# Spread values in four buffers, and an earlier place for DeltaNet's decay vectors, their columns and its scaled keys

### What is the reference?

```python
# retention, mLSTM (layer 0) and GLA (layer 1): state of a chunk, decay and weights differ
S = decay * S + einsum('bhsd,bhse->bhde', k * w, v)          # w: gamma powers, w_last, or exp(bl - bc)

# gated DeltaNet (layer 1)
qc, kc = l2norm(qc) * DK ** -0.5, l2norm(kc)                 # after convolution and silu
beta = sigmoid(b_c)
g = -exp(a_log) * softplus(a_c + dt_bias)
gc = cumsum(g)
A = beta * einsum('bhtd,bhsd->bhts', kc, kc) * dec_strict
rhs = [beta * v, beta * exp(gc) * kc]
sol = triangular_solve(A + I, rhs)
S = exp(gl) * S + einsum('bhsd,bhse->bhde', kc * exp(gl - gc), u)
```

### What was edited?

The spread values of retention, mLSTM and GLA get four buffers, one a head; the third and fourth of GLA lie where DeltaNet's and GLA's projections were, so that GpSimd waits for `l_wq` first. mLSTM's decayed values wait for all of retention's state matmuls. The product for GLA's prompt state (`lvp`) is made before the store of DeltaNet's last head. In DeltaNet's loop the third part of the decay vectors and the copy of the columns are made one unit sooner on VectorE, ScalarE's exponentials stand at the end of unit 2 and no longer in unit 3, and the keys are scaled ahead of the weight subtraction of unit 10 and no longer behind it.

```diff
-        vb = [carve(dring, 4480, 1152, SEGS, 128), carve(dring, 0, 1152, SEGS, 128)]
+        vb = [carve(dring, at_, 1152, SEGS, 128) for at_ in (4480, 0, 1152, 2304)]
...
-        lb = [carve(dring, 1280, 1152, SEGS, 128), carve(dring, 2432, 1152, SEGS, 128)]
+        lb = [carve(dring, 1280, 1152, SEGS, 128), carve(dring, 2432, 1152, SEGS, 128), carve(proj, 20 * T, 1152, SEGS, 128), carve(proj, 16 * T, 1152, SEGS, 128)]
...
@@ ScalarE, loop over the units of layer 1 @@
-                if n == 3:
-                    tables(LNEXP)
-                    act.wait_ge(*at("g_gc", 1))
-                    A(GROW[3][:, 0:T], GROW[2][:, 0:T], EXP)
-                    A(GROW[5][:, 0:T], GROW[5][:, 0:T], EXP)
-                    A(GROW[1][:, 0:11], GROW[2][:, T:T + 11], EXP).then_inc(s("g_eg"), 1)
...
                     A(P[:, m, :], ps, f, scale=64 ** -0.5 if m in (16, 17) else 1.0).then_inc(s("q_ev"), 1)
+                if n == 2:
+                    tables(LNEXP)
+                    act.wait_ge(*at("g_gc", 1))
+                    A(GROW[3][:, 0:T], GROW[2][:, 0:T], EXP)
+                    A(GROW[5][:, 0:T], GROW[5][:, 0:T], EXP)
+                    A(GROW[1][:, 0:11], GROW[2][:, T:T + 11], EXP).then_inc(s("g_eg"), 1)
                 if n - 1 in CONVS:
                     conv_out(CONVS.index(n - 1))
...
@@ GpSimd, retention (mLSTM alike) @@
             for h in range(H):
-                if h >= 2:
-                    pool.wait_ge(*at("r_state_pe", h - 1))
-                G.tensor_tensor(vb[h % 2][0:R2], vtok[0:R2, 2, 128 * h:128 * h + 128].unsqueeze(1).to_broadcast([R2, SEGS, 128]),
+                G.tensor_tensor(vb[h][0:R2], vtok[0:R2, 2, 128 * h:128 * h + 128].unsqueeze(1).to_broadcast([R2, SEGS, 128]),
...
             pool.wait_ge(*at("m_tok", 6))
+            pool.wait_ge(*at("r_state_pe", 4))
...
@@ GpSimd, DeltaNet's stores and GLA @@
             for h in range(H):
+                if h == H - 1:
+                    pool.wait_ge(*at("l_tok", 3))
+                    pool.wait_ge(*at("g_state_pe", 4))
+                    G.tensor_tensor(lvp[0:R2], vtl[0:R2, 2, :].rearrange("p (a b) -> p a b", a=4),
+                                    blk[0:R2, 0:1].unsqueeze(2).to_broadcast([R2, 4, 128]), MUL).then_inc(s("l_vb0"), 1)
                 pool.wait_ge(*at("g_stu", h + 1))
...
-            pool.wait_ge(*at("l_tok", 3))
-            last = G.tensor_tensor(lvp[0:R2], vtl[0:R2, 2, :].rearrange("p (a b) -> p a b", a=4),
-                                   blk[0:R2, 0:1].unsqueeze(2).to_broadcast([R2, 4, 128]), MUL)
-            last.then_inc(s("l_vb0"), 1)
+            pool.wait_ge(*at("l_wq", 4))
             for h in range(H):
-                if h >= 2:
-                    pool.wait_ge(*at("l_state_pe", h - 1))
-                G.tensor_tensor(lb[h % 2][0:R2], vtl[0:R2, 2, 128 * h:128 * h + 128].unsqueeze(1).to_broadcast([R2, SEGS, 128]),
+                G.tensor_tensor(lb[h][0:R2], vtl[0:R2, 2, 128 * h:128 * h + 128].unsqueeze(1).to_broadcast([R2, SEGS, 128]),
...
@@ VectorE, loop over the units of layer 1 @@
+                if n == 8:
+                    dve.wait_ge(*at("g_l2r", 1))
+                    link(TT(P[:, 4:8, :], P[:, 4:8, :], sqn, MUL))
+                    TT(kb, P[:, 4:8, :], kb, MUL).then_inc(s("g_kb"), 1)
                 if n + 2 < NU1:
                     unit1_lo(n + 2)
-                if n in (0, 1, 3):
-                    g_rows(n - n // 2)
-                if n == 4:
+                if n < 3:
+                    g_rows(n)
+                if n == 3:
                     dve.wait_ge(*at("g_colpe", 1))
...
-                if n == 8:
-                    dve.wait_ge(*at("g_l2r", 1))
-                    link(TT(P[:, 4:8, :], P[:, 4:8, :], sqn, MUL))
-                    TT(kb, P[:, 4:8, :], kb, MUL).then_inc(s("g_kb"), 1)
```

More of the change, by code:

```diff
@@ L827, in r_state @@
                 pe.wait_ge(*at("r_vb", h + 1))
-                state_mm("r_", h, ktok, vd, vb[h % 2], slice(128 * h, 128 * h + 128), RPAIRS[h], 0)
+                state_mm("r_", h, ktok, vd, vb[h], slice(128 * h, 128 * h + 128), RPAIRS[h], 0)
             def decays(h, bank, free):
@@ L855, in m_state @@
                 pe.wait_ge(*at("m_vb", h + 1))
-                state_mm("m_", h, ktok, vd, vb[h % 2], slice(128 * h, 128 * h + 128), MPAIRS[h], 5)
+                state_mm("m_", h, ktok, vd, vb[h], slice(128 * h, 128 * h + 128), MPAIRS[h], 5)
             pe.wait_ge(*at("xlo", 2))
@@ L1240, in _ @@
                     last = mm(PS[:, b, :], ktl[0:R2, 2, 128 * (h // 2):128 * (h // 2) + 128],
-                              lb[h % 2][0:R2, 1 + 4 * j:5 + 4 * j, :].rearrange("p a b -> p (a b)"), start=True, stop=True)
+                              lb[h][0:R2, 1 + 4 * j:5 + 4 * j, :].rearrange("p a b -> p (a b)"), start=True, stop=True)
                 last.then_inc(s("l_state_pe"), 1)
@@ L1863, in _ @@
             for h in range(H):
-                if h >= 2:
-                    pool.wait_ge(*at("m_state_pe", h - 1))
-                G.tensor_tensor(vb[h % 2][0:R2], vtok[0:R2, 2, 128 * h:128 * h + 128].unsqueeze(1).to_broadcast([R2, SEGS, 128]),
+                G.tensor_tensor(vb[h][0:R2], vtok[0:R2, 2, 128 * h:128 * h + 128].unsqueeze(1).to_broadcast([R2, SEGS, 128]),
                                 wl2[0:R2, h, :].unsqueeze(2).to_broadcast([R2, SEGS, 128]), MUL).then_inc(s("m_vb"), 1)
```

### What did one profiled run look like?

One profiled execution on the slowest core, in us unless ns is written; L12 is line 12 of the kernel. 1 busy time (PEld: TensorE's weight loads), 2 busy tenths in 40 slices (PEclk: granted clock), 3 DMA queues, 4 the chain that ended last, 5 costly groups with the idle time before them and its releaser, 6 DMA issues.

```text
span 1480.2 us, 18628 instructions
## 1 busy us (share of the span) xinstructions
PE 1412.1 (95%) x8026; PEld 1209.5 (82%) x8026; DVE 986.9 (67%) x942; ACT 719.4 (49%) x605; POOL 246.9 (17%) x166
## 2 busy tenths in 40 slices
PE   7999998999999989999988988999999999999997
PEld 6898886799999788998666666888888888888884
DVE  4533476654454566853657557788898879888887
ACT  3434312433333456421213335767786777677771
POOL 0110403000000001000422040000000002366672
PEclk9999998999999988999988988999999999999998
DMA  6432633646443122222044356999999995400003
GB/s 252 152 101 95 228 112 92 213 135 192 148 130 115 39 86 88 90 72 58 11 139 138 152 199 269 362 384 386 377 382 393 384 382 197 156 29 15 15 1 115
DMA packets 80890, 254.81 MB, mean 172 GB/s; under 512 B 11568, under 2 KB 47700, under 8 KB 68008
## 3 DMA queue, kind: packets, MB, share of 16 engines
q1 hardware_dynamic: 66008, 224.53, 41.6%
q0 software_dynamic: 14800, 29.10, 6.2%
HBM read 306.09 MB, written 16.70 MB: 218 GB/s over the span
## 4 chain that ended last, share of the span: by engine, by line
PE 82%; DVE 10%; DMA 3%; ACT 3%; issue 2%; POOL 0%; POOLq 0%; SPq 0%; DVEq 0%; ACTq 0%
PE PS L619 11%; PE PS L621 10%; PE PS L620 10%; PE PS L1325 8%; PE PS L1323 8%; PE PS L1328 8%; PE PS L1346 3%; PE PS L1350 3%; PE PS L1347 3%; PE PS L599 3%; PE PS L1025 2%; PE PS L737 2%; DMA u_raw<-in_w_moe 1%; DVE u_lo L2625 1%; PE PS L743 1%
## 5 line engine op out<-in xcount | busy, mean ns | idle before, releaser
L2625 DVE TENSOR_TENSOR u_lo<-u_raw,u_hi 128x2816 fp32r<-128x2816 f32 x144 | 441.8, 3089 | 102.7 <-ACT u_hi L1759 102.5
L1759 ACT ACTIVATE u_hi<-u_raw 128x2816 fp32r<-128x2816 f32 x144 | 367.8, 2562 | 154.5 <-DMA u_raw<-in_w_moe 110.8
L619 PE MATMUL PS<-x_in_hi,p_hi 128*128 128x304 f32 x480 | 157.7, 328 | 10.6 <-DVE x_in_lo L2005 10.6
L620 PE MATMUL PS<-x_in_lo,p_hi 128*128 128x304 f32 x480 | 148.0, 308 | 0.0
L621 PE MATMUL PS<-x_in_hi,p_lo 128*128 128x304 f32 x480 | 147.9, 308 | 0.0
L1323 PE MATMUL PS<-u_hi,xg_hi 128*128 128x512 f32 x576 | 141.7, 378 | 5.2 <-DVE xg_lo L2707 2.8
L1325 PE MATMUL PS<-u_hi,xg_lo 128*128 128x512 f32 x576 | 142.5, 380 | 0.0
L1328 PE MATMUL PS<-u_lo,xg_hi 128*128 128x512 f32 x576 | 141.1, 377 | 0.0
L619 PE MATMUL PS<-x_out_hi,w_parts 128*128 128x304 f32 x416 | 128.0, 308 | 6.9 <-DVE x_out_lo L2005 6.9
L1951 POOL DMA_INDIRECT u_raw<-in_w_moe,wpick x48 | 117.1, 2439 | 93.9 <-PE PS L1328 59.5
L621 PE MATMUL PS<-x_out_hi,w_parts 128*128 128x304 f32 x416 | 127.2, 306 | 0.0
(11 more groups left out here) (532 smaller groups left out, 2487.4 us busy)
## 6 DMA issues: line engine op xcount, KB each, us to landing
u_raw<-in_w_moe SPq DMA_DIRECT2D x96, 1408.0 KB, 8.3
p_raw<-in_w_first SPq DMA_DIRECT2D x40, 512.0 KB, 3.5
p_raw<-in_w_second SPq DMA_DIRECT2D x28, 512.0 KB, 3.5
dring<-in_ffn_w_down SPq DMA_DIRECT2D x8, 1408.0 KB, 6.9
wring<-in_ffn_w_gate SPq DMA_DIRECT2D x9, 1024.0 KB, 5.5
wring<-in_ffn_w_up SPq DMA_DIRECT2D x9, 1024.0 KB, 8.8
wring<-in_w_out SPq DMA_DIRECT2D x2, 2048.0 KB, 7.7
o_rows<-zT POOLq DMA_DIRECT2D x6, 512.0 KB, 6.1
```

Source lines behind the costliest of these rows:

```text
L619: mm(out, w[0], x[0], start=start, stop=False)
L620: mm(out, w[0], x[1], start=False, stop=False)
L1759: A(uhi[n % HIS][:], uraw[n % RAW][:], COPY).then_inc(s("u_hi"), 1)
L2625: TT(ulo[n % RAW][:], uraw[n % RAW][:], uhi[n % HIS][:].bitcast(F32), SUB).then_inc(s("u_lo"), 1)
```

### How long did it take before?

| | us |
|---|---|
| median of three runs | 1481.62 (1475.42 to 1487.12) |
| the profiled execution's own time | 1482.02 |
| its span | 1480.2 |
| TensorE busy, matmuls | 1412.1 (95%), 8026 instructions |
| VectorE busy | 986.9 (67%) |
| ScalarE busy | 719.4 (49%) |
| GpSimd busy | 246.9 (17%) |
| mean granted TensorE clock | 0.969 of full speed |

### What did the forecast say?

TensorE, busy in 95% of the span, was taken to set the time. Waits of 5.6 us plus 4 us of clock gave together 9 to 10 us: 1472 us, range 1464 to 1480.

### What happened to the run time?

New time over old: 0.988, so faster.

| | before | after |
|---|---|---|
| median | 1481.7 us (1475.42 to 1487.12) | 1463.77 us (1459.96 to 1466.19) |
| span of the profiled execution | 1480.2 us | 1459.6 us |
| TensorE busy | 1412.1 us | 1404.8 us |
| mean granted TensorE clock | 0.969 | 0.977 |

Timed a second time, the changed kernel took 1464.43 us, a ratio of 0.9862 (0.9842 to 0.9882).

A forecast was written before the change was run, and what follows sets the result against it.

The forecast's parts named there:

- the first wait: DeltaNet, before the columns are transposed: TensorE's 4.2 us wait, decay vectors about 3.3 us sooner, under 1 us left.
- The second wait: DeltaNet, before the scaled keys' matmuls: TensorE's 2.3 us wait, taken as gone.
- new short waits: Behind DeltaNet's two waits: VectorE lags a faster TensorE and new short waits appear; no size of their own given.
- The clock: Behind DeltaNet's two waits: about 6.1 and 5.1 us lost to a lower TensorE clock, 4 us of the 11 counted on.
- The buffers at zero: Retention, mLSTM and GLA: four buffers take waits off GpSimd alone, none of TensorE's waits is released by GpSimd; zero gain.
- GLA's buffers at zero: GLA: no TensorE wait is released by GpSimd, so its four spread buffers were put at zero gain.

### Why the prediction named the right way and too small a step

The change was forecast at 1472 us (1464 to 1480) and came to 1463.77 us, 18 us below the kernel before and not 9 to 10. The main cause is TensorE's clock in DeltaNet's first units. From the transposing of the decay columns to that of the key tokens both kernels do the same matmuls and wait once for 2.3 us, yet that took 51.3 us before, at a granted clock of 0.78, and 41.3 us after, at 1.00. So 10 us came back where the forecast counted on 4 us. With 3.4 us of the first wait and 3 to 4 us at the end of mLSTM this makes up 16 to 17 of the 18 us, as an estimate.

**The first wait: right.** VectorE's last decay-vector operation was to come about 3.3 us sooner and leave under 1 us of TensorE's 4.2 us wait. The wait is 0.8 us. With VectorE's part put back in its old place, and ScalarE's exponentials left early, the wait was 4.2 us again and the kernel took 1471.96 us, 7.5 us more than the changed kernel beside it.

**The second wait: right in itself, but not shown to bring time.** The 2.3 us wait for the scaled keys, which the forecast took as gone, went. A wait of 2.3 us for the key tokens came two units later. Moving the keys alone took 1479.26 us beside 1482.35 us, which the interval does not tell from no change (0.996 to 1.0002); moving the decay vectors and columns alone took 1468.45 us beside 1482.35 us, ratio 0.9915, and with the keys moved as well the ratio was 0.9916. The forecast did say that new short waits would appear, but booked their cost against the clock and not against this wait.

**The clock: the step that was mis-sized.** The forecast worked out some 11 us lost to the lower level and said "I count on 4 us of the 11", because VectorE would lag and new short waits appear. A new short wait came, and the clock read 1.00 all the same: 10 us came back. The stretch from the columns to the key tokens took 49.9 to 51.3 us in all five profiled executions with DeltaNet as it was, and 41.3 to 42.8 us in all eight without the 4.2 us wait. Nor is it one lucky execution: over the whole run the mean granted clock was 0.967 in nine executions of the kernel before and 0.975 in five of the changed kernel timed beside them. With the 4.2 us wait cut to 0.8 us and the 2.3 us wait for the keys left standing, the clock from 505 to 600 us was 1.00, so the first wait is the dear one: 3.4 us in itself, and most of the clock. It is not the whole story: with the keys moved and the 4.2 us wait left standing, the stretch took 42.8 to 46.9 us in four executions, which speaks for a loss that the two waits share, though by its times alone moving the keys is not told from no change. "TensorE: Matmul & The Clock Gate" in the Trainium skill (Part 1, the two states) has the clock at 2.4 GHz when busy and 1.2 GHz after idling; the lower clock behind the 4.2 us wait agrees with that, while 0.84 behind a 2.3 us wait in the kernel before, and 1.00 behind one of the same length after, are not explained by it.

**The buffers at zero: the second step that failed, for mLSTM.** TensorE indeed never waited for a spread buffer, and the forecast concluded that the buffers win nothing. But GpSimd's third and fourth mLSTM spreads, released late, ran from 225 to 230 us, just when VectorE scaled the normalised output, and held it up: four scalings took 4.8 us in place of 1.2 us, and TensorE waited 5.4 us for the low part made from them in place of 2.6 us. The four buffers for retention and mLSTM alone took 1475.97 us beside 1480.11 us; the two buffers of before, with the spreads held back until VectorE was done, took 1476.75 us beside the same 1480.11 us. Each time the interval just reaches 1, so the 3 to 4 us lean on the traces: with all of the change and its four buffers, but the spreads held to the very moment of the scaling, the scalings took 4.8 us again and TensorE waited 6.2 us. At the first matmul behind that wait the changed kernel's trace had won 5.4 us; 0.8 us of that came at 48 us, at a wait that the change doesn't touch. The step that failed was to read an engine's effect from the waits on its results alone, and not from what its work does to another engine's durations. "SBUF — State Buffer" in the Trainium skill (SBUF: two separate sides) says of the port pair that VectorE and GpSimd share that it "is an exclusive lock, not a bandwidth split"; the traces agree, with scalings of 0.37 us that took up to 2.2 us under a spread.

**GLA's buffers at zero: right by the time.** Alone they took 1480.06 us beside 1480.11 us, though a multiplication on VectorE fell from 2.96 to 1.43 us and TensorE's wait behind it from 5.0 to 3.2 us.

The parts alone (ratios to the kernel before of 0.9916 for DeltaNet, 0.9979 for retention and mLSTM, 1.0007 for GLA) multiply to 0.9902; the whole was 0.9878 and, in the second measurement, 0.9862. The 4 to 6 us between are no more than the intervals of the parts allow, and are not accounted for beyond that. Open, too, is why a 2.3 us wait goes with a half clock behind the 4.2 us wait and with none where that is short.

### What carries over to other kernels?

A short wait of the engine that sets the time may have to be priced with the clock behind it: read the granted clock in the stretch after the wait. Here 10 of the 11 us missing there came back; two later waits of 4.5 and 5.0 us were shortened to 1.7 and 0.4 us in the same trace, and the clock around them did not rise. So trace the same stretch in several executions, and compare the time between two fixed instructions. An engine that nobody waits for can still hold another one back, so look for operations that take several times longer in one place than elsewhere, and for what ran on the other engine just then. The remedy is the moment, not the buffer: a wait that moved GpSimd's work by 5 us shortened TensorE's wait as much as two more buffers did, and with two more buffers at the wrong moment the wait was back.

### What did the runs show that was not expected?

- VectorE's scaling of 128x304 values takes 0.37 us alone and up to 2.2 us under a GpSimd spread (2.1 us alone): it ends about when the spread ends, not in proportion. With two of DeltaNet's spreads beside them VectorE's scans went from 3.26 to 5.13 us, and these spreads took 2.6 us each in place of 2.1 us. Among VectorE's state updates mLSTM's spreads took 3.0 us; the first update kept its 1.22 us, and the second took 1.81 us.
- The half clock differs between executions of one and the same kernel: with the keys alone moved the clock from 505 to 600 us was 0.98 in one and 0.93 in another, and the executions lay between 1470.51 and 1483.22 us.
